# A hybrid decoder step on one core: gated-delta tiles interleaved, and stages joined at their seams

### What is the reference?

```
kk = (beta k_i . k_j) * decay_ij          # per chunk, i > j
A = I + strict_lower(kk)
u, w = solve(A, [beta v, beta k exp(g)])  # unit lower triangular
v_new = u - w S;   o = (q exp(g)) S + lower(q k^T * decay) v_new
S = S * g_last + k_tail^T v_new           # carried to the next chunk
```

### What does the change do?

1. The first two weight pieces of the projection move to `phase_load`: issued on SyncE's queue after the sample rows and ahead of the memory rows. Their buffers and semaphores live across the stages.
2. `phase_small` and `phase_rows` become one stage: 17 of the 19 transpose groups first, then the 16-column products, the memory keys, the last two groups, the memory values, the key transposes. The weights of the values land in `OT`.
3. `phase_mem` loads the first filler piece of `phase_gdn_prep`, and `phase_gdn` that of `phase_sample` (after 4 units of its own). `ready=1` tells the filler that this piece has landed. In `phase_sample` two units run ahead of the first transposes.
4. `phase_gdn`: the head of tile t+1 is cut into pieces that run inside the levels of tile t (`between`), on second buffers for MT and XT and a buffer of its own for the first matrix. The levels issue all XTY products and then all YXT products, each with a semaphore of its own; VectorE updates X first, then XT. In the last level the XTY products and the X update are gone. Half of the NW copy moves to ScalarE. The output transposes of tile t-1 come in level 2 of tile t. Filler units: two before the first tile, one inside each tile's tail, two around the last transposes (eight as before). The hardware loops over the levels are written out.

```diff
 phase_load, SyncE
             sp.dma_start(xt[0:NB, NT, :], x["x_sample"]...)
+            for i in range(2):
+                sp.dma_start(g.IW[i], wv[:, :, i * 256:(i + 1) * 256]).then_inc(g.s_iw[i], 16)
             sp.dma_start(mt[:, :, :], x["mem_prompt"]...)
 phase_rows, TensorE (phase_small is gone)
+            for n in range(JB):
+                rows(n)
+            pe.wait_ge(s_w[0], 16)
+            (16 products of w_ba)
+            memory(0)
+            pe.wait_ge(s_bac, 1)
+            rows(JB)
+            pe.wait_ge(s_cw, 16)
+            rows(JB + 1)
+            pe.wait_ge(s_cp, JB)
+            memory(1)
+            pe.wait_ge(s_mc, 2)
+            (8 transposes of mem_k)
 phase_mem and phase_gdn, SyncE
+            GateFiller(nc, g, x, "mem", 0, 0, 0).load_first(sp, 0, s_next)
+            sp.wait_ge(s_next, 16)
...
+            sp.wait_ge(filler.done, 4)
+            filler.load_first(sp, G_PREP + G_GDN, s["next_gate_w_loaded"])
 phase_gdn, TensorE
+            def between(t, l):
+                if l == 0:
+                    (t: wait vn_ready, os_used)
+                    key_products(two(6), t, CG, "qk_done")
+                if l == 1 and t + 1 < NT:
+                    pe.wait_ge(s["qk_ready"], t + 1)
+                    decay_rows(t + 1)
+                if l == 2 and t:
+                    out_transposes(t - 1)
+                if l == 3 and t + 1 < NT:
+                    pe.wait_ge(s["diff_ready"], t + 2)
+                    key_products(KKB(t + 1), t + 1, CG + 4, "kk_done")
+                if l == 4 and t + 1 < NT:
+                    mask_transposes(t + 1)
+            for t in range(NT):
+                for l in range(LV):
+                    for a in range(2):
+                        (Y products of half a)
+                        if a == 0:
+                            between(t, l)
+                    if l < LV - 1:
+                        for a in range(2):
+                            (XTY products of half a).then_inc(s["xy_done"], 1)
+                    for a in range(2):
+                        (YXT products of half a).then_inc(s["yx_done"], 1)
+                state_scores(t)
+                (W, values, S products)
+                filler.products(pe, 1)
+                (state update, outputs)
+            filler.products(pe, 1)
+            out_transposes(NT - 1)
+            filler.products(pe, 1)
 phase_gdn, VectorE
+            def between(t, l):
+                if l == 0: query_matrix(t)
+                if l == 2 and t: out_rows(t - 1)
+                if t + 1 == NT: return
+                if l == 1: decay_differences(t + 1)
+                if l == 3: key_matrix(t + 1)
+                if l == 4: first_transpose(t + 1)
+                if l == 5: first_inverse(t + 1)
+                for l in range(LV):
+                    between(t, l)
+                    (X updates if l < LV - 1, then XT updates)
+                (output scale, NW low half, VN, S, O, norms: in this order)
 phase_gdn, ScalarE, after the levels of tile t
+                    if l == 1 and t + 1 < NT:
+                        decays(t + 1)
+                act.wait_ge(s["w_done"], t + 1)
+                nc.scalar.activation(NW[HD:P, :, :], ..., ACT.Copy, scale=-1.0)
+                filler.copies(act, 1)
+                (square, Ln, Exp of the outputs)
 phase_sample, TensorE
+            filler.products(pe, 2)
             pe.wait_ge(s["conv_loaded"], 16)
             (12 transposes)
-            filler.products(pe, 3)
+            filler.products(pe, 1)
```

More of the change, by code:

```diff
@@ L479, in phase_small @@
     with ExitStack() as ctx:
[L480 to L491, removed]
-                sp.wait_ge(s_cp, 3 + 2 * j)
-                sp.dma_start(dst.rearrange("b (m p) h d -> p (b m) (h d)", p=P), src[:, :, :]).then_inc(s_out, 16)
-            sp.wait_ge(s_out, 32)
@@ L583, in _, with memory @@
                 ins.then_inc(s_tp, 1)
+            def memory(j):
+                pe.wait_ge(s_w[1 + j], 16)
+                for m in range(2):
+                    for k in range(KC):
+                        ins = nc.tensor.matmul(g.PS[:, bank(j, m), :], g.MT[:, k, m * P:(m + 1) * P], wm[j][:, k, :],
+                                               start=k == 0, stop=k == KC - 1)
+                    ins.then_inc(s_mm, 1)
+            for n in range(JB):
+                rows(n)
+            pe.wait_ge(s_w[0], 16)
@@ L590, in _, with memory @@
-            nc.vector.tensor_copy(g.CS[:, :, :], g.PT[:, CG:CG + 12, SEQ:T]).then_inc(s_cp, 1)
+                nc.vector.tensor_copy(jobs[n][1], jobs[n][2](n % 4)).then_inc(s_cp, 1)
+            def memory(j, dst):
+                for m in range(2):
+                    dve.wait_ge(s_mm, 2 * j + m + 1)
+                    nc.vector.tensor_copy(dst[:, m, :], g.PS[:, bank(j, m), :]).then_inc(s_mc, 1)
+            for n in range(JB):
+                rows(n)
+            nc.vector.tensor_copy(g.CS[:, :, :], g.PT[:, CG:CG + 12, SEQ:T])
@@ L814, in load @@
     def load(self, eng):
-        for n in range(self.count // 2):
+        for n in range(self.ready, self.count // 2):
             if n >= 2:
@@ L1066, in _ @@
-                with pe.Fori(0, LV // 2) as i:
-                    for p in range(2):
-                        pe.wait_ge(s["ms_ready"], i * 2 + (t * LV + p + 1))
+                    c, r = h // 2, HD * (h % 2)
+                    ins = nc.tensor.matmul(OS(h % 2)[:, c, :], g.PT[r:r + HD, CG + c, t * P:(t + 1) * P], g.S[r:r + HD, c, :],
+                                           start=True, stop=True)
+                ins.then_inc(s["os_done"], 1)
+            decay_rows(0)
+            key_products(KKB(0), 0, CG + 4, "kk_done")
@@ new lines, in _ @@
+                            ins.then_inc(s["xy_done"], 1)
+                    for a in range(2):
+                        if l == LV - 1:
+                            pe.wait_ge(s["xt_ready"], n_count(t, l - 1, a))
+                            pe.wait_ge(s["y_copied"], n_count(t, l, a))
+                        for h in range(4 * a, 4 * a + 4):
+                            ins = nc.tensor.matmul(two(4)[:, h, :], Y[:, h, :], XTt[:, h, :], start=True, stop=True)
+                        ins.then_inc(s["yx_done"], 1)
@@ L1120, in _, with decay_differences @@
             link = Link(dve, s["link"])
-            for t in range(NT):
-                st = slice(t * H, (t + 1) * H)
-                L = t * (2 * LV + 2)
+            def decay_differences(t):
                 dve.wait_ge(s["gcb_done"], t + 1)
```

409 lines of the change are left out of this document (234 added, 175 removed).

### What does the profiler show before the change?

The page is one execution under the profiler, slowest core; times in us unless marked ns, Lnnn a source line. Parts: engine busy times, 40 slices in busy tenths (PEclk is TensorE's granted clock), DMA queues, the critical chain, the costliest instruction groups (busy, mean ns, idle before and its releaser), DMA issues. The chain is left out here.

```text
span 1942.2 us, 25784 instructions
## 1 busy us (share of the span) xinstructions
PE 1772.5 (91%) x10004; PEld 1354.2 (70%) x10004; DVE 652.4 (34%) x1106; ACT 306.3 (16%) x580; POOL 417.7 (22%) x570
## 2 busy tenths in 40 slices
PE   7999998885899889869999898999999999999958
PEld 6887764553778888858785354778777877787733
DVE  1470003345534444527133365312221222122206
ACT  0010000442331111121300101111111111111111
POOL 3100000110012322300000003444444444444200
PEclk8999999797999979979999988999999999999979
DMA  6577422001110000033321171799999999999737
GB/s 209 188 228 217 152 83 102 1 0 44 44 44 1 0 1 1 0 94 89 130 87 65 63 312 61 286 362 353 369 363 373 361 359 355 361 356 358 297 126 315
DMA packets 104695, 350.08 MB, mean 180 GB/s; under 512 B 17029, under 2 KB 37565, under 8 KB 85420
## 3 DMA queue, kind: packets, MB, share of 16 engines
q1 hardware_dynamic: 84180, 300.32, 42.6%
q0 software_dynamic: 20448, 48.85, 7.2%
HBM read 331.39 MB, written 34.05 MB: 188 GB/s over the span
## 5 line engine op out<-in xcount | busy, mean ns | idle before, releaser
L2032 PE MATMUL PS<-w_gu,moe_xt 128*96 128x128 f32 x2048 | 383.9, 274 | 0.0
L2031 PE MATMUL PS<-moe_xt,w_gu 128*128 128x96 f32 x1920 | 348.3, 263 | 3.5 <-DVE moe_xt L2143 3.5
L2031 PEld LDWEIGHTS PS<-moe_xt,w_gu 128*128 128x128 f32 x1920 | 291.1, 192 | 21.5 <-issue 21.5
L2032 PEld LDWEIGHTS PS<-w_gu,moe_xt 128*96 128x96 f32 x2048 | 254.8, 165 | 0.0
L351 PE MATMUL PS<-XT,in_w 128*128 128x260 f32 x1024 | 230.9, 387 | 8.5 <-DMA in_w<-in_w_in 8.5
L2043 PE MATMUL PS<-w_d,moe_ht 128*96 128x512 f32 x512 | 230.4, 593 | 0.4 <-issue 0.4
L351 PEld LDWEIGHTS PS<-XT,in_w 128*128 128x128 f32 x1024 | 195.4, 192 | 42.8 <-DMA in_w<-in_w_in 8.7
L1950 POOL DMA_INDIRECT rows<-scratch_h,gather_index x180 | 183.9, 1022 | 89.6 <-POOL gather_index L1943 51.3
L2043 PEld LDWEIGHTS PS<-w_d,moe_ht 128*96 128x96 f32 x512 | 78.6, 164 | 103.1 <-issue 103.1
L2149 DVE TENSOR_TENSOR moe_h<-moe_sg,PS 96x128 f32<-96x128 f32 x64 | 18.1, 283 | 347.5 <-ACT moe_sgt L2097 347.5
L1955 POOL DMA_INDIRECT scratch_expert_rows<-moe_y,moe_scol x64 | 61.0, 953 | 295.9 <-DVE moe_xt L2143 168.1
(11 more groups left out here) (431 smaller groups left out, 2029.3 us busy)
## 6 DMA issues: line engine op xcount, KB each, us to landing
w_gu<-in_w_exp_gate SPq DMA_DIRECT2D x64, 1024.0 KB
w_gu<-in_w_exp_up SPq DMA_DIRECT2D x64, 1024.0 KB
w_d<-in_w_exp_down SPq DMA_DIRECT2D x64, 1024.0 KB, 6.8
in_w<-in_w_in SPq DMA_DIRECT2D x16, 1024.0 KB, 6.5
fin_row<-scratch_expert_rows SPq DMA_DIRECT2D x16, 1024.0 KB, 20.2
OT<-in_cache_sb_k SPq DMA_DIRECT2D x24, 256.0 KB, 3.6
OT<-in_cache_sb_v SPq DMA_DIRECT2D x24, 256.0 KB, 2.9
VT<-in_w_in POOLq DMA_DIRECT2D x5, 1024.0 KB, 6.4
```

The costliest lines, as they stand in the source:

```text
L2031: nc.tensor.matmul(col_major, WG[w][:, j, k, P:2 * P], xt[b][:, k, :], start=first, stop=False)
L2032: nc.tensor.matmul(row_major, xt[b][:, k, :], WG[w][:, j, k, 0:P], start=False, stop=False)
```

### How fast was the old version?

| what | us |
|---|---|
| median of 3 runs | 1943.72 (1940.64 to 1943.91) |
| the profiled execution, its own time | 1943.77 |
| its span, first to last instruction | 1942.2 |
| end of projection to start of stick-breaking attention | 281.1 to 341.8 |
| gated-delta stage | 563.9 to 836.8 |
| sample stage | 837.7 to 939.4 |

### What was expected?

TensorE was taken as the bound, busy 1772.5 of 1942.2 us. Gains of 1.5 + 8.4 + 4.3 + 57.8 + 14.1 = 86.1 us from 1943.77 left 1857.7, say 1857.5; range 1849 to 1873.

### What happened to the run time?

The edit saved 3.9% of the run time.

The changed kernel takes 1866.6 us (median of 4 runs, 1865.2 to 1870.45) against 1942.18 for the kernel before (4 runs, 1940.22 to 1943.91): ratio 0.9614, 95% interval 0.9596 to 0.9633. The forecast was 1857.5, range 1849 to 1873: the range holds, the narrower 1852 to 1863, which had 65%, does not, and the gain is 75.6 us where 86 were forecast. The profiled execution, the fastest of the four, took 1865.2 us (span 1863.6, mean granted clock 0.961 against 0.947), so the two profiles stand 78.6 us apart.

What follows compares the result with a forecast made beforehand.

Steps and rivals of the forecast that it cites:

- Load and projection, 1.5: Load stage: weights asked for ahead of the memory rows let the projection start at 20.9 to 22.3 us; gain 1.5.
- the sign of being wrong that the prediction named: Load stage: memory rows landing so late that the projection starts where it did, at 22.96 us.
- up to 2.8 more: Projection opening: extra gain in us if the clock is high at the start, which it was not before.
- The joined stage, 8.4: Merged memory and row stage: stick-breaking attention starts at 333.4 us instead of 341.79; gain 8.4, bounds 7.4 to 9.5.
- Between the stages, 0: Attention stage: seam pause stays near 3.6 us, so its cold start stays as it is; no gain counted.
- Prep, 4.3: Prep stage: first filler piece loaded a stage earlier removes its transfer wait; gain 4.3 us, bounds 2.5 to 4.4.
- The gated-delta stage, 57.8: Gated-delta tiles: middle tiles of 49.0 us instead of 69.2, stage end at 779.0; gain 57.8, bounds 50 to 60.
- The sample stage, 14.1: Sample stage: two units run at once, leaving 87.1 us of work only; gain 14.1, bounds 10.5 to 14.5.
- the level stall: Rival, gated-delta levels: head pieces ahead of X and XT updates make the next level wait; about 1874 us, chance 9%.
- The tile boundary: Rival, gated-delta: boundary not covered, each of three loses 2.8 to 3.5 us; 1866 to 1868, chance 10%.
- The clock gave both ways: Rival: projection and attention stage open at 2.4 GHz, giving more; 1850 to 1855 us, chance 10%.
- TensorE was not starved: Rival, gated-delta: written-out loops starve TensorE of instructions; 23 ns more per record cancels the 86 us; chance 2%.

Runs made afterwards that it cites:

- experiment 5: Changed kernel with the first 2 MB of projection weights issued behind the memory rows and small constants, still in the load stage: 1857.81 us.
- experiment 9: Changed kernel with the joined stage split again into the two functions of the kernel before, memory projections first: 1873.74 us.
- experiments 3 and 4: Changed kernel with VectorE's first mask behind its X update, 1862.91 us; or with GpSimd's level 5 mask waiting until that first mask is done, 1861.29 us.
- experiment 10: Changed kernel with the filler unit in each gated-delta tile's tail moved from between VN's and the outputs' products to behind the latter: 1876.59 us.

### Why the prediction came out as it did

The span gained 78.6 us where the terms add up to 86.1. Against the sum the gated-delta stage gave 5.5 us too little, the two attention stages 2.9 and prep 1.5; the joined stage gave 1.3 more and the load and projection 0.7 more. The range was wide enough for that. Term by term:

- **Load and projection, 1.5.** The size is near (2.2 in the profile), by luck; the mechanism is not the one forecast. The step that failed is the landing of the memory rows: the sum had them at 16.6 us and the projection's start at 20.9 to 22.3. TensorE starts on them at 18.04. From there to the projection it is 5.7 us, just what the upper end of the sum allows for cold transposes, so all that lies beyond it is the late landing. The start is 23.73, behind its old place; the sign of being wrong that the prediction named, the memory rows so late that the start is where it was, is what the trace shows. The gain at the end came from the clock at the opening, 2.9 us in the first 160 records, which the text named ("up to 2.8 more") and left out of its 1.5. The order in the queue decides the start, as experiment 5 shows: the same load asked for later gives 7 us more there.
- **The joined stage, 8.4.** It gave 9.7. The first groups start 1.50 us after the projection's end, as forecast, and run at the full clock: 9.1 us for the 17 groups, where the sum had taken over the 10.2 us of the kernel before, at a granted clock of 0.84; that is most of the difference. `w_ba` takes 7.18 us. By the rule in the Trainium skill's TensorE: Matmul & The Clock Gate, Part 4, that the full clock does not engage for transpose mode, these products would have come out of the transposes at the low clock; the trace disagrees, with a granted clock of 1.00 over the transposes and over the products behind them, as it did before the change. Where `w_ba` really started low, behind an idle TensorE in experiment 9, it took 9.69. Taken apart, the stage costs 10.4 us.
- **Between the stages, 0.** The forecast kept the attention stage's length, "I expect the cold start to stay as it is". The first score group did stay (4.60), but the low clock lasted to 350 us and caught other groups as well: -3.8 us there, while the attention to memory gave back 0.9. The profiles show this as clock alone, the same records at half speed. It is not the change's doing: six of the kernels, some with the changed load and joined stages, have this stage at 95.1 to 95.9 us and six at 99.4 to 99.5. Why the clock falls on more groups in one and on fewer in the next was not settled.
- **Prep, 4.3.** The first unit came 4.6 us nearer to the stage's opening, but undoing the early piece gives back only 3.2, so 1.4 of it, which the text counted as the piece's, come from elsewhere: with the piece loaded in its own stage the wait is 2.94 us in the changed kernel's setting and was 4.35 before. 1.7 us were lost again until level 0, nearly all in the head filler (9.37 us for 32 records against 7.77; it opens at the low clock).
- **The gated-delta stage, 57.8.** The term that was mis-sized: from level 0 to the sample stage it gained 52.3. The mechanism was right, tiles of 50.6 instead of 49.0. But the 1.6 us that are missing in a middle tile are the rest of two larger errors. The head's pieces were charged too much: the 6.0 us read from the earlier trace rows held key products at a granted clock of 0.57 (629.13 to 632.44 us), and in the changed kernel the same pieces take 4.6 us. The levels were charged too little: the six levels with their waits take 33.1 us (617.84 to 656.39, less the pieces) where the sum had 30.3. Of these 2.8 us, 0.64 are the wait for X at one level, behind a first mask that GpSimd's mask doubles (experiments 3 and 4, worth 0.87 with what follows it); 0.25 are ScalarE's Y, late at level 0, where the text had 0.1 to 0.3 and charged nothing; 0.7 are levels of 5.48 us instead of 5.34 (726.18 to 731.66), five times; 0.2 are in the last level, and the other 1.0 lies in levels with a piece in them, which are longer than 5.48 even without it. The tail was 0.2 us over. At the piece's right price the sum would have said 47.6, so the levels are what it had wrong.
- **The sample stage, 14.1.** Measured 14.1, 87.1 us long; undoing the pieces costs 14.0.

Of the rivals, the level stall came back in a small way, once a tile and not at each level. The tile boundary is covered: all that is left of a wait there is the 0.25 us for ScalarE's Y. What covers it was not tested by itself; experiment 10 bares another wait, that for VN inside the tail. The clock gave both ways: the projection opened at 2.4 GHz in this profile, one half of that rival, and in two more of the nine kernels, while the attention stage opened low. TensorE was not starved: 49.68 of 50.57 us busy. The early pieces do their work.

### What carries over to other kernels?

A load moved a stage earlier is also a load moved in front of something: look at who stands behind it in the queue before asking what it hides. A filler unit can be worth more than the wait that it fills: behind a bare wait of 0.86 us the next groups ran at half the clock in two tiles of four, so price a wait with what may follow it. Before a duration from the old trace goes into a sum, read the granted clock beside it: here two terms, the transposes of the joined stage and the head's pieces, held low-clock time. Where GpSimd has slack, keep its masks from running beside a VectorE instruction of the critical chain that reads two inputs from SBUF. And hold two kernels together by the stage that was edited: stages that nobody touched differed by up to 7 us from profile to profile.

### What was not expected of the hardware?

- VectorE's 128x1024 mask with two SBUF inputs took 1.22 us alone and 2.36 beside a GpSimd mask; its X update, with one input in PSUM, took 0.64 us with or without one.
- A single wait of 0.86 us in an otherwise full stretch was followed by 3 us at a granted clock of 0.57; TensorE had been busy for 5.00 of 5.00 us at 1.00 until then. The same wait one tile later left the clock at 1.00.
- SyncE's issue of the memory rows (1 MB) took 3.58 us behind two weight pieces of 1 MB and 0.40 ahead of them.
- The same load stage let the projection end anywhere in a range of 3.1 us over nine kernels, with starts within 1.0 us, by when the clock rose. A gain of 1 or 2 us at such a place can't be read from one profile.
